# A two-layer diffusion backbone step: fill rows and caches after the first norm, rotary tables loaded apart, the last expert rows added in one PSUM group, rotary keys in four column groups, queries in 128-column tiles

## The chip, the cores and the metric

The program runs on one core of a Trainium2 chip. The time is device microseconds (us) of one execution, from the host's call to its end; the profile gives beside it the span from the first to the last instruction. Everything is computed in float32. Of the engines, TensorE (PE) multiplies matrices and writes into eight PSUM banks, VectorE (DVE) and ScalarE (ACT) do elementwise work and move PSUM contents to SBUF, GpSimd (POOL) helps and issues DMAs, and SyncE (SP) issues the stream of weights. A DMA is spread over 16 DMA engines, which serve several queues: q1 is the one that SP fills, q0 the one of POOL, q10 the one of ACT.

## What is computed

128 context tokens and 256 latent tokens (384 in all) pass through two layers. Cut to what the change touches:

```
for l in range(2):
    h   = rms_norm(x, n1) * (1 + sc1) + sh1        # sc1, sh1 from silu(c) @ w_mod
    # mixer A: 8 query heads, 2 key heads of 64, rotary on the latent tokens
    # mixer B: q_b = rms_norm(qra) @ b_wq -> 8 heads of 64 (no rotary) + 32 (rotary)
    #          one rotary key of 32 columns, k_rope = kra, shared by the 8 heads
    #          latent tokens also read the cached keys and values of 128 past tokens
    # mixer C: gated linear recurrence
    x   = x + g1 * (gated sum of the three) @ w_out
    h   = rms_norm(x, n2) * (1 + sc2) + sh2
    x   = x + g2 * sum over a token's 2 of 16 experts of (weight * expert(h))
y = rms_norm(x, final_g)
```

## The kernel before

Activations lie transposed: a tile `xT` of 128 partitions, 8 blocks (j) of the model width, and 384 tokens, which are three token tiles t. Weights come as slabs of 128 x 4096 numbers (2 MB), issued by SP in one fixed order (`slab_order`); four ring slots and, for the experts, four more hold them. SP issues slab i once the slab that lay in its slot was read. The order starts m0, m1, m2, m3 (modulation weights), qa, kv, m4, qr, m5, bwq, m6, bwkv, ic; the experts come as eg, eu (up) and ed (down) slabs for a pair of experts at a time, and the last of a layer are ed14 and ed15, followed in layer 0 by qa and kv of layer 1.

Every engine has its own program in code order; a wait on a semaphore holds back all that stands behind it. `made(name, key)` is the wait for a result, `freed_by(key)` for a bank's reader, `full(key)` for a bank's matmuls.

**Start.** SP issues the small inputs (`cv`, `con`, `par`, `lbl`, `fing`, semaphore `dma_con`), m0, the tokens `xT`, m1 to m3 and the mask `lmask` (`dma_mask`). `con` holds identity and ones matrices and, at columns CA, SA, CB, SB, four rotary tables of 256 columns. POOL at the same time issues three copies of 1 MB from a zero half of a weight slab into the DRAM buffer `ybuf` (blanks, L2067) and four loads of cached keys and values (`kcT`, `vc`, `ckvcT`, `krcT`, L2068 to L2071). PE multiplies c by m0 to m3 (`first_rows`, L1030), ACT squares the tokens, PE sums them (`norm`, L1005, in four column groups of 32), DVE makes `hT`, and PE begins the qa projection (L1140).

**Projections.** `project` runs 8 matmuls of 128 columns over 384 tokens (helper `gemm`, L995). The rotary key kr is 8 such matmuls of 32 output rows into partitions 64 to 95 (ACT copies them to `krT`, L1515, DVE rotates them, POOL copies them to all heads, L2075). The B queries are 8 heads x 3 matmuls with 96 output rows (ACT copies, L1532, into `qB`), rotated by DVE over all heads at once (L1800 to L1803). Then keys and values of B, and attention.

**Experts.** Where no expert has over 64 tokens (the case here), `pe_short` gathers each pair's rows with a matmul against a selection matrix, runs up, down, and sends the weighted-out rows of pairs 0 to 5 by an indirect DMA into `ybuf`, whose rows not written must be zero: hence the blanks. Pairs 6 (SENT) and 7 are not sent: `add_back(p)` multiplies their rows `yg` by the transposed weights `back` into one bank per j (L624), and DVE adds the bank to `xT` (L814). The rows sent come back as `ytok` (ACT issues the loads, L704), ACT scales the first of a token's two, DVE adds the second (L833, signal `ysum`), PE transposes the 24 blocks (L654), DVE adds them to `xT` (L845). In PE's program this stands before `down(7)` (L602) and `add_back(7)`.

Of the kernel before, what the change touches and what calls it, by code (L numbers as in the profile page):

```python
# [156 lines left out]
def program(nc, A, known):  # L157
# [5 lines left out]
    with ExitStack() as ctx:  # L163
# [363 lines left out]
        def pe_short(pe, l, cur):  # L527
# [118 lines left out]
            for t in range(TT):  # L646
                pe.wait_ge(*made("ysum" + W_, t))
                for g in range(2):
                    key = ("yt", l, t, g)
                    ps, reader = take(key)  # L650
                    pe.wait_ge(*reader)
                    for i in range(4):
                        j = 4 * g + i
                        mm = nc.tensor.transpose(ps[:, i * P:(i + 1) * P], ytok[:, t, 0, j * P:(j + 1) * P], con[:, IDN:IDN + P])  # L654
                    mm.then_inc(*fills(key))
# [80 lines left out]
        def dve_short(ve, l):  # L736
# [66 lines left out]
            def add_rows(p):  # L803

                for j in range(KT):
                    key = ("yb", l, p, j)
                    ve.wait_ge(*full(key))
                    if p == PAIRS - 1:
                        for t in range(TT):
                            ve.wait_ge(*freed_by(("yt", l, t, j // 4)))  # L810
                    elif p > SENT:
# [24 lines left out]
            for t in range(TT):  # L836
                cols, g2 = slice(t * P, (t + 1) * P), int(t > 0)
                for g in range(2):
                    key = ("yt", l, t, g)
                    for j in range(4 * g, 4 * g + 4):  # L840
                        ve.wait_ge(*freed_by(("yb", l, PAIRS - 2, j)))
                    ve.wait_ge(*full(key))
                    for i in range(4):
                        j = 4 * g + i
                        ins = V.scalar_tensor_tensor(xT[:, j, cols], held(key)[:, i * P:(i + 1) * P], mod[:, l, 5 * KT + j, g2:g2 + 1], xT[:, j, cols],  # L845
                                                     ALU.mult, ALU.add)
                    ins.then_inc(*frees(key))
# [129 lines left out]
        def _(pe):  # L977
# [147 lines left out]
            for l in range(DEPTH):  # L1125
# [35 lines left out]
                gemm(("kr", l), ps[NOPE:NOPE + ROPE, 0:T], [(kr[:, k, 0:ROPE], hT[:, k, :]) for k in range(KT)])  # L1161
# [14 lines left out]
                for h in range(HEADS):  # L1176
                    ps, reader = take(("qb", l, h))
# [3 lines left out]
                closes(("qb", l, HEADS - 1))  # L1181
# [262 lines left out]
        def _(sc):  # L1444
# [53 lines left out]
            for l in range(DEPTH):  # L1498
# [16 lines left out]
                nc.scalar.activation(krT[NOPE:NOPE + ROPE, 0:T], ps[NOPE:NOPE + ROPE, 0:T], ACT.Copy).then_inc(*frees(("kr", l)))  # L1515
# [13 lines left out]
                for h in range(HEADS):  # L1529
                    sc.wait_ge(*full(("qb", l, h)))  # L1530
                    ps = held(("qb", l, h))
                    nc.scalar.activation(qB[0:QB_W, h, :], ps[0:QB_W, 0:T], ACT.Copy, scale=SCALE_B).then_inc(*frees(("qb", l, h)))  # L1532
# [174 lines left out]
        def _(ve):  # L1707
# [112 lines left out]
            for l in range(DEPTH):  # L1820
# [26 lines left out]
                ve.wait_ge(*freed_by(("qb", l, HEADS - 1)))  # L1847
# [203 lines left out]
        def _(po):  # L2051
# [10 lines left out]
            for l in range(DEPTH):  # L2062
                if l:
                    po.wait_ge(*made("x_ready", (l, 1, KT - 1)))
                blank = A["W"][index_of[l, "qc0"], :, SLAB // 2:SLAB].rearrange("p (k d) -> p k d", k=2)
                for t in range(TT):
                    po.dma_start(ybuf[l][2 * P * t:2 * P * (t + 1), :].rearrange("(p k) d -> p k d", k=2), blank).then_inc(dma_blank, 16)  # L2067
# [116 lines left out]
def lay_out(inputs):  # L2184
# [17 lines left out]
    for i, (l, name, size) in enumerate(order):  # L2202
# [11 lines left out]
        elif name == "bwq":  # L2214
            s = rows(x["b_wq"][l])
# [74 lines left out]
```

## Time and profile before

| | us |
|---|---|
| median of 3 runs | 1783.08 (1781.46 to 1783.73) |
| profiled execution | 1783.4 |
| its span | 1781.2 |
| PE busy | 1654.0 (93%) |
| DVE busy | 828.1 (46%) |
| DMA queue q1, share of 16 engines | 47.0% |

A matmul in float32 stands as two records in the profile, a transpose as one, so "x16" is 8 matmuls. A pair such as "start, duration" gives us from the span's start. What stands in brackets is the idle time of the engine before the row and what ended it. The span is 2.2 us shorter than the execution's time.

### The profile page before, as it was taken

To read this page: it belongs to the slowest core of one execution; us is meant where nothing else is said; L and a number is where in the kernel's file an instruction comes from. 1 tells how busy PE (TensorE), PEld (TensorE's weight loads), DVE (VectorE), ACT (ScalarE), POOL (GpSimd) and SP (SyncE) were. 2 spreads that over 40 slices of the span, in tenths; PEclk is the share of its full clock that TensorE was granted. 3 is DMA by queue.
4 is the path that set the end of the run, shared out by engine and by line. 5 is a ranking of instruction groups with operands and counts; after the bars stand their busy time and mean duration, and the time that the engine had idled before them with its cause. 6 is when DMAs were issued, how large, how long until landed. Compare 5 with 4: busy or idle time off the path is not lost.

```text
span 1781.2 us, 25697 instructions
## 1 busy us (share of the span) xinstructions
PE 1654.0 (93%) x10194; PEld 945.4 (53%) x10194; DVE 828.1 (46%) x1868; ACT 434.9 (24%) x1007; POOL 254.1 (14%) x334
## 2 busy tenths in 40 slices
PE   3999999999999979999889999999998997999996
PEld 1655656665556655444346465565665664555443
DVE  0455754767765530011255574658575553110114
ACT  2125613323320041011112462232332003110102
POOL 1000004607500000000000000452461000000000
PEclk8999999999999989999999999999999998999998
DMA  9425014143154628999952300411414652599992
GB/s 378 189 98 195 1 45 174 49 186 123 42 203 188 283 95 362 414 426 428 426 200 74 145 1 30 189 49 72 190 49 195 236 215 116 229 415 428 427 426 123
DMA packets 30510, 361.44 MB, mean 203 GB/s; under 512 B 4296, under 2 KB 5672, under 8 KB 7728
## 3 DMA queue, kind: packets, MB, share of 16 engines
q1 hardware_dynamic: 26416, 341.29, 47.0%
q0 software_dynamic: 3104, 12.13, 1.8%
q10 hardware_dynamic: 864, 6.29, 0.9%
q8 instruction: 85, 1.39, 0.3%
q14 instruction: 41, 0.34, 0.1%
HBM read 352.42 MB, written 15.24 MB: 206 GB/s over the span
## 4 chain that ended last, share of the span: by engine, by line
PE 81%; DMA 9%; DVE 6%; issue 3%; ACT 1%; SPq 0%; DVEq 0%; ACTq 0%; POOLq 0%
PE bank L995 46%; PE bank L573 9%; PE bank L602 5%; PE bank L544 5%; DMA sb_slabs<-in_W 5%; DMA sb_arena<-ybuf 3%; PE bank L1140 2%; PE bank L1308 2%; PE bank L1254 2%; PE bank L1053 2%; PE bank L1237 1%; DMA ybuf<-sb_tmp,sb_idx 1%; PE bank L1079 1%; PE bank L1395 1%; PE bank L1343 1%
## 5 line engine op out<-in xcount | busy, mean ns | idle before, releaser
L995 PE MATMUL bank<-sb_arena,sb_slabs 128*128 128x384 f32 (+3 forms) x2016 | 685.9, 496 | 5.1 <-ACT sb_arena L1666 5.1
L995 PEld LDWEIGHTS bank<-sb_arena,sb_slabs 128*128 128x128 f32 (+2 forms) x2016 | 375.4, 190 | 270.7 <-issue 46.3
L1748 DVE SCALAR_TENSOR_TENSOR sb_arena<-sb_slabs,sb_cv,sb_arena 128x512 f32<-128x512 f32 x238 | 159.1, 747 | 0.0
L2096 POOL DMA_INDIRECT ybuf<-sb_tmp,sb_idx x12 | 11.8, 987 | 734.7 <-ACT sb_arena L696 734.7
L573 PE MATMUL bank<-sb_slabs,sb_arena 128*64 128x512 f32 x512 | 112.4, 594 | 4.0 <-DMA sb_slabs<-in_W 4.0
L573 PE MATMUL bank<-sb_arena 128*64 128x512 f32 x512 | 112.4, 594 | 0.3 <-issue 0.3
L544 PEld LDWEIGHTS bank<-sb_arena 128*128 128x128 f32 x768 | 91.0, 199 | 18.1 <-issue 11.4
L544 PE MATMUL bank<-sb_arena 128*128 128x128 f32 x768 | 94.0, 285 | 6.4 <-DVE sb_arena L748 6.4
L1724 DVE RECIPROCAL sb_arena<-sb_arena 128x384 f32<-128x384 f32 x22 | 56.1, 2550 | 92.2 <-ACT sb_arena L1468 92.2
L433 POOL TENSOR_TENSOR sb_arena<-sb_arena 64x256 f32<-64x256 f32 x84 | 70.2, 835 | 196.0 <-DVE sb_arena L1926 190.4
L1626 ACT ACTIVATE sb_arena<-sb_arena 64x256 f32<-64x256 f32 x168 | 70.7, 421 | 81.3 <-DVE sb_arena L438 70.7
L995 PE MATMUL bank<-sb_tmp,sb_slabs 128*128 128x384 f32 x256 | 84.0, 488 | 2.6 <-issue 2.6
L438 POOL TENSOR_TENSOR sb_arena<-sb_arena 64x256 f32<-64x256 f32 x84 | 69.9, 832 | 86.2 <-ACT sb_arena L1626 86.1
L573 PEld LDWEIGHTS bank<-sb_slabs,sb_arena 128*64 128x64 f32 x512 | 37.6, 137 | 74.2 <-issue 74.2
L573 PEld LDWEIGHTS bank<-sb_arena 128*64 128x64 f32 x512 | 37.7, 137 | 68.2 <-issue 68.2
L995 PEld LDWEIGHTS bank<-sb_tmp,sb_slabs 128*128 128x128 f32 x256 | 48.2, 190 | 36.1 <-issue 3.7
L438 DVE TENSOR_TENSOR sb_arena<-sb_arena 64x256 f32<-64x256 f32 x84 | 65.9, 784 | 0.0
L674 ACT ACTIVATE sb_arena<-bank 128x512 f32<-128x512 f32 x32 | 19.1, 597 | 183.2 <-PE bank L544 183.2
L775 DVE TENSOR_TENSOR sb_arena<-sb_arena,bank 128x512 f32<-128x512 f32 x16 | 11.0, 688 | 113.2 <-PE bank L573 113.2
L443 DVE TENSOR_TENSOR sb_arena<-sb_arena 64x256 f32<-64x256 f32 x84 | 62.3, 741 | 2.5
L443 POOL TENSOR_TENSOR sb_arena<-sb_arena 64x256 f32<-64x256 f32 x84 | 59.6, 710 | 5.7
L602 PE MATMUL bank<-sb_slabs,sb_arena 128*64 128x512 f32 x256 | 58.9, 613 | 0.0
(229 smaller groups left out, 1824.8 us busy)
## 6 DMA issues: line engine op xcount, KB each, us to landing
sb_slabs<-in_W SPq DMA_DIRECT2D x108, 2048.0 KB, 13.3
sb_arena<-in_W SPq DMA_DIRECT2D x48, 2048.0 KB, 18.1
ybuf<-in_W POOLq DMA_DIRECT2D x6, 1024.0 KB, 13.4
sb_slabs<-in_W SPq DMA_DIRECT2D x6, 1024.0 KB, 7.6
sb_arena<-ybuf ACTq DMA_DIRECT2D x6, 1024.0 KB, 19.4
sb_slabs<-in_W SPq DMA_DIRECT2D x2, 1152.0 KB, 10.5
sb_xT<-in_xT SPq DMA_DIRECT2D x1, 1536.0 KB, 22.2
out_y<-sb_arena SPq DMA_DIRECT2D x2, 768.0 KB, 3.3
```

The costliest lines, as they stand in the source:

```text
L433: E.tensor_tensor(halves(Ql[n][r], b, qs), halves(qd[r, :, cols], b, qs), halves(decay, b, qs), ALU.mult).then_inc(*signal(f"lev_{tag}", ( ...
L438: E.tensor_tensor(halves(Kl[n + 1][r], b, ks), halves(keys_at(n, cols)[r], b, ks), halves(decay, b, qs, edge), ALU.mult)\
L443: step(E.tensor_tensor(halves(Pp[r], b, qs), halves(decay, b, qs), halves(decay, b, ks, edge), ALU.mult))
L544: mm = nc.tensor.matmul(ps[:, i * P:(i + 1) * P], lhsT=htok[:, t, c * P:(c + 1) * P], rhs=pick[:, p % 3, t, :], start=(t == 0), stop=(t == ...
L573: mm = nc.tensor.matmul(ps[half, :], lhsT=hg[:, k, half], rhs=w[i][:, k, :], start=(k == 0), stop=(k == KT - 1))
L602: mm = nc.tensor.matmul(ps[n][half, :], lhsT=actT[:, f, half], rhs=w[i][:, f, n * 512:(n + 1) * 512], start=(f == 0), stop=(f == FT - 1))
L995: mm = nc.tensor.matmul(out, lhsT=w, rhs=a, start=(i == 0), stop=(i == n - 1))
L1053: mm = nc.tensor.matmul(ps[:, 2 * c + g:2 * c + g + 1], lhsT=sums_of[l, i][:, g, c * P:(c + 1) * P], rhs=con[:, ONES:ONES + 1], start=True ...
L1140: mm = nc.tensor.matmul(banks[c][:, 0:T], lhsT=tile(l, "qa", c)[:, k, :], rhs=hT[:, k, :], start=(k == 0), stop=(k == KT - 1))
L1626: nc.scalar.activation(halves(Kl[n][r], b, qs), halves(keys_at(n - 1, cols)[r], b, qs), ACT.Copy)\
L1724: step(V.reciprocal(std[:, s, :], std[:, s, :]))
L1748: ins = V.scalar_tensor_tensor(sums[:, g, 0:n], w[:, k, 0:n], cv[:, 2 * k + g:2 * k + g + 1], sums[:, g, 0:n], ALU.mult, ALU.add)
```

## The change

Five edits.

1. The rotary tables leave the first load of `con`; they are loaded after `lmask`, on the same semaphore, whose wait becomes 32.
2. POOL issues the four cache loads in layer 0 only when the first norm's last block is made, and the blanks, in both layers, only after its copy of the rotary key.
3. kr becomes 32 matmuls of 32 x 96, four side by side in the four column groups; ACT copies four pieces of 32 x 96.
4. `bwq` is laid out anew on the host: first the 8 heads' rotary columns, then the others. Six full tiles of 128 (QBT) replace eight of 96; the first two (QBR) hold the rotary parts. ACT copies 4 or 2 pieces per tile, 16 in all, and DVE's rotation waits for the second tile alone.
5. The 24 transposes and their 24 additions go. `down(7)` and `add_back(7)` follow `turn(7)` at once, and in each bank of `add_back(7)` three matmuls of `ytok` against the identity are added to the product; DVE adds the sum once.

```
 def add_back(p):
+    last = p == PAIRS - 1
     pe.wait_ge(*made("rows_out", (l, p)))
     pe.wait_ge(*freed_by(("bk", l, p)))
+    if last:
+        for t in range(TT):
+            pe.wait_ge(*made("ysum" + W_, t))
     for j in range(KT):
...
-        mm = nc.tensor.matmul(ps[:, 0:T], lhsT=yg[:, p % 2, j * P:(j + 1) * P], rhs=back[:, p % 2, :], start=True, stop=True)
+        mm = nc.tensor.matmul(ps[:, 0:T], lhsT=yg[:, p % 2, j * P:(j + 1) * P], rhs=back[:, p % 2, :], start=True, stop=not last)
+        if last:
+            for t in range(TT):
+                mm = nc.tensor.matmul(ps[:, t * P:(t + 1) * P], lhsT=ytok[:, t, 0, j * P:(j + 1) * P], rhs=con[:, IDN:IDN + P],
+                                      start=False, stop=(t == TT - 1))
         mm.then_inc(*fills(key))
...
     turn(PAIRS - 1)
-    for t in range(TT):
-        pe.wait_ge(*made("ysum" + W_, t))
...
-                mm = nc.tensor.transpose(ps[:, i * P:(i + 1) * P], ytok[:, t, 0, j * P:(j + 1) * P], con[:, IDN:IDN + P])
...
     down(PAIRS - 1)
     add_back(PAIRS - 1)
...
-    gemm(("kr", l), ps[NOPE:NOPE + ROPE, 0:T], [(kr[:, k, 0:ROPE], hT[:, k, :]) for k in range(KT)])
+    for k in range(KT):
+        for q in range(4):
+            mm = nc.tensor.matmul(ps[ROPE * q:ROPE * (q + 1), 0:QUARTER], lhsT=kr[:, k, 0:ROPE],
+                                  rhs=hT[:, k, q * QUARTER:(q + 1) * QUARTER], start=(k == 0), stop=(k == KT - 1))
...
-    for h in range(HEADS):
+    for c in range(QBT):
...
-        gemm(("qb", l, h), ps[0:QB_W, 0:T], [(w[:, k, h * QB_W:(h + 1) * QB_W], qr[:, k, :]) for k in range(QT)])
+        gemm(("qb", l, c), ps[:, 0:T], [(w[:, k, c * P:(c + 1) * P], qr[:, k, :]) for k in range(QT)])
...
+        if c < QBR:
+            for i in range(4):
+                ins = nc.scalar.activation(qB[NOPE:QB_W, 4 * c + i, :], ps[ROPE * i:ROPE * (i + 1), 0:T], ACT.Copy, scale=SCALE_B)
+        else:
+            for i in range(2):
+                ins = nc.scalar.activation(qB[0:NOPE, 2 * (c - QBR) + i, :], ps[NOPE * i:NOPE * (i + 1), 0:T], ACT.Copy, scale=SCALE_B)
...
-    ve.wait_ge(*freed_by(("qb", l, HEADS - 1)))
+    ve.wait_ge(*freed_by(("qb", l, QBR - 1)))
...
     for l in range(DEPTH):
         if l:
             po.wait_ge(*made("x_ready", (l, 1, KT - 1)))
+        else:
+            po.wait_ge(*made("h_ready", (0, 1, KT - 1)))
...
         if i == NEXT - 1:
             sp.dma_start(region[:, REGION - MASKS:], A["lmask"]).then_inc(dma_mask, 16)
+            sp.dma_start(con[:, CA:NCON], A["con"][:, CA:NCON]).then_inc(dma_mask, 16)
```

How POOL's own program stands at its start, before the change (`ybuf` rows are the blanks, `in_kcT` to `in_krcT` the caches, COPY the rotary key's spreading, `in_s` the recurrence's states):

```order
6 L2067 DMA ybuf<-in_W 128x2048 x3
7 L2068 DMA sb_arena<-in_kcT 128x2x128
8 L2069 DMA sb_arena<-in_vc 128x128
9 L2070 DMA sb_arena<-in_ckvcT 128x2x128
10 L2071 DMA sb_arena<-in_krcT 32x128
11 L2075 COPY sb_arena<-sb_arena 32x4096
12 L2079 DMA sb_arena<-in_s 64x512
```

And with the change:

```order
6 L2065 DMA sb_arena<-in_kcT 128x2x128
7 L2066 DMA sb_arena<-in_vc 128x128
8 L2067 DMA sb_arena<-in_ckvcT 128x2x128
9 L2068 DMA sb_arena<-in_krcT 32x128
10 L2072 COPY sb_arena<-sb_arena 32x4096
11 L2075 DMA ybuf<-in_W 128x2048 x3
12 L2079 DMA sb_arena<-in_s 64x512
```

The three blanks moved from the head of the queue to behind the copy. On PE, from the rotary key (first row) to the B queries (last row) of layer 0, before:

```order
14 L995 MATMUL bank<-sb_arena,sb_slabs 32x384 x8
15 L995 MATMUL bank<-sb_arena,sb_slabs 128x384 x32
16 L1079 MATMUL bank<-sb_tmp,sb_con 128x384 x3
17 L995 MATMUL bank<-sb_arena,sb_slabs 128x384 x8
18 L1030 MATMUL bank<-sb_slabs,sb_cv 32x512 x8
19 L1079 MATMUL bank<-sb_tmp,sb_con 128x384 x2
20 L995 MATMUL bank<-sb_arena,sb_slabs 96x384 x24
```

and with the change:

```order
14 L1148 MATMUL bank<-sb_arena,sb_slabs 32x96 x32
15 L980 MATMUL bank<-sb_arena,sb_slabs 128x384 x32
16 L1064 MATMUL bank<-sb_tmp,sb_con 128x384 x3
17 L980 MATMUL bank<-sb_arena,sb_slabs 128x384 x8
18 L1015 MATMUL bank<-sb_slabs,sb_cv 32x512 x8
19 L1064 MATMUL bank<-sb_tmp,sb_con 128x384 x2
20 L980 MATMUL bank<-sb_arena,sb_slabs 128x384 x18
```

Nothing moved there; the first row's shape and the last row's shape and count are new. On PE at the end of layer 0's experts (up of pair 7, weights transposed, activations transposed, `ytok` transposed, down of pair 7, rows added back), before:

```order
270 L573 MATMUL bank<-sb_arena 64x512 x16
271 L573 MATMUL bank<-sb_slabs,sb_arena 64x512 x16
272 L613 MATMUL bank<-sb_con,sb_arena 128x128 x3
273 L583 MATMUL bank<-sb_con,sb_arena 128x128 x4
274 L654 MATMUL bank<-sb_con,sb_arena 128x128 x24
275 L602 MATMUL bank<-sb_slabs,sb_arena 64x512 x16
276 L624 MATMUL bank<-sb_arena,sb_tmp 128x384 x8
```

and with the change (the last two rows come eight times in turn):

```order
270 L575 MATMUL bank<-sb_arena 64x512 x16
271 L575 MATMUL bank<-sb_slabs,sb_arena 64x512 x16
272 L615 MATMUL bank<-sb_con,sb_arena 128x128 x3
273 L585 MATMUL bank<-sb_con,sb_arena 128x128 x4
274 L604 MATMUL bank<-sb_slabs,sb_arena 64x512 x16
275 L630 MATMUL bank<-sb_arena,sb_tmp 128x384
276 L633 MATMUL bank<-sb_con,sb_arena 128x128 x3
```

The transposes went from ahead of down, and 24 matmuls against the identity came in behind it.

## Rows read from the trace of the kernel before

**Rows 1.** The page: the chain that ended last, shares of the span by engine.
```profile
PE 81%; DMA 9%; DVE 6%; issue 3%; ACT 1%; SPq 0%; DVEq 0%; ACTq 0%; POOLq 0%
```

**Rows 2.** The chain in order of time: start us, us, what.
```profile
4.63 26.58 DMA sb_slabs<-in_W
31.25 3.64 PE bank L1030 x16
...
79.01 5.36 PE bank L1153 x48
...
113.07 5.16 PE bank L995 x16
...
121.57 15.48 PE bank L995 x48
...
705.62 7.02 PE bank L602 x32
```

**Rows 3.** DMA issues, 0 to 50 us: size of one, median us to landing.
```profile
sb_slabs<-in_W SPq DMA_DIRECT2D x8, 2048.0 KB, 19.8
ybuf<-in_W POOLq DMA_DIRECT2D x3, 1024.0 KB, 10.9
...
sb_cv<-in_cv SPq DMA_DIRECT2D x1, 23.0 KB, 1.7
...
sb_fing<-in_fing SPq DMA_DIRECT2D x1, 4.0 KB, 14.1
```

**Rows 4.** Stretches: us, engines' busy us (count), PEclk, DMA share, GB/s.
```profile
10.00:15.00 5.00, 0.00 (x0) 0.00 (x0) 0.00 (x0) 0.00 (x0) 0.00 (x0) 1.00 0.91 281
...
35.00:40.00 5.00, 5.00 (x80) 4.31 (x84) 0.00 (x0) 4.98 (x10) 0.00 (x0) 0.55 1.03 428
```

**Rows 5.** Timeline of the start: start us, us, engine, line, operation, idle before.
```profile
22.76 3.41 PE L1030 MATMUL bank<-sb_slabs,sb_cv 128*32 128x512 f32 x16 [22.76 <-DMA sb_slabs<-in_W]
...
48.70 22.57 PE L1140 MATMUL bank<-sb_arena,sb_slabs 128*128 128x384 f32 x64 [1.85 <-DVE sb_arena L1787]
```

**Rows 6.** DMA issues, 26 to 27 us: the qa slab.
```profile
sb_slabs<-in_W SPq DMA_DIRECT2D x1, 2048.0 KB, 20.6
```

**Rows 7.** Timeline of the projections, layer 0.
```profile
90.33 0.48 ACT L1515 ACTIVATE sb_arena<-bank 32x384 f32<-32x384 f32 x1 [3.68 <-PE bank L995]
...
104.84 3.59 POOL L2075 COPY sb_arena<-sb_arena 32x4096 f32<-32x4096 f32 x1 [99.27 <-DVE sb_arena L1803]
...
120.14 19.94 SPq L2127 DMA_DIRECT2D sb_slabs<-in_W  x3
...
127.41 0.49 ACT L1532 ACTIVATE sb_arena<-bank 96x384 f32<-96x384 f32 x1 [1.45 <-PE bank L995]
```

**Rows 8.** Timeline of the end of layer 0's experts, and the next norm.
```profile
882.20 0.60 ACT L683 ACTIVATE sb_arena<-bank 128x512 f32<-128x512 f32 x1 [0.53 <-PE bank L583]
...
891.92 1.28 DVE L833 SCALAR_TENSOR_TENSOR sb_arena<-sb_arena 128x1024 f32<-128x1024 f32 x1 [5.50 <-ACT sb_arena L710]
...
895.16 7.59 PE L602 MATMUL bank<-sb_slabs,sb_arena 128*64 128x512 f32 x32
...
903.91 5.43 PE L624 MATMUL bank<-sb_arena,sb_tmp 128*128 128x384 f32 x16 [1.16 <-ACT sb_arena L696]
...
904.86 5.29 DVE L814 SCALAR_TENSOR_TENSOR sb_xT<-bank,sb_mod,sb_xT 128x128 f32<-128x128 f32 x16 [1.29 <-PE bank L624]
...
910.21 1.53 PE L1005 MATMUL bank<-sb_tmp,sb_con 128*32 128x96 f32 x64 [0.87 <-DVE sb_xT L814]
```

**Rows 9.** DMA issues at 852.4 us: slab ed15 of layer 0.
```profile
sb_slabs<-in_W SPq DMA_DIRECT2D x1, 2048.0 KB, 35.8
```

**Rows 10.** DMA issues at 1711.95 us: slab ed15 of layer 1.
```profile
sb_slabs<-in_W SPq DMA_DIRECT2D x1, 2048.0 KB, 37.2
```

**Rows 11.** Timeline of the end of layer 1's experts.
```profile
1753.00 8.74 PE L602 MATMUL bank<-sb_slabs,sb_arena 128*64 128x512 f32 x32
...
1763.85 5.29 DVE L814 SCALAR_TENSOR_TENSOR sb_xT<-bank,sb_mod,sb_xT 128x128 f32<-128x128 f32 x16 [1.29 <-PE bank L624]
```

More of the change, by code:

```diff
@@ L44 @@
 QT, CT = Q_RANK // P, KV_RANK // P
+QBT = HEADS * QB_W // P
+QBR = HEADS * ROPE // P
 BW = 512
@@ L645, in pe_short @@
             turn(PAIRS - 1)
-            for t in range(TT):
-                pe.wait_ge(*made("ysum" + W_, t))
[L648 to L653, printed above, removed]
-                        mm = nc.tensor.transpose(ps[:, i * P:(i + 1) * P], ytok[:, t, 0, j * P:(j + 1) * P], con[:, IDN:IDN + P])
-                    mm.then_inc(*fills(key))
             down(PAIRS - 1)
@@ L807, in add_rows @@
                     ve.wait_ge(*full(key))
[L808 to L811, printed above, removed]
+                    if p > SENT:
                         ve.wait_ge(*freed_by(("yb", l, p - 1, j)))
@@ L835, in dve_short @@
             ve.wait_ge(*freed_by(("mod", l, NMOD - 1)))
[L836 to L847, printed above, removed]
             rows_out(PAIRS - 1)
@@ L1160, in _ @@
                     pe.wait_ge(*reader)
-                gemm(("kr", l), ps[NOPE:NOPE + ROPE, 0:T], [(kr[:, k, 0:ROPE], hT[:, k, :]) for k in range(KT)])
+                for k in range(KT):
+                    for q in range(4):
+                        mm = nc.tensor.matmul(ps[ROPE * q:ROPE * (q + 1), 0:QUARTER], lhsT=kr[:, k, 0:ROPE],
+                                              rhs=hT[:, k, q * QUARTER:(q + 1) * QUARTER], start=(k == 0), stop=(k == KT - 1))
+                mm.then_inc(*fills(("kr", l)))
                 project(l, "kv", 3, ("qr", l, 0), last=True)
@@ L1175, in _ @@
                     pe.wait_ge(*made("normed", (f"qr{c}", l)))
-                for h in range(HEADS):
-                    ps, reader = take(("qb", l, h))
+                for c in range(QBT):
+                    ps, reader = take(("qb", l, c))
                     if reader:
                         pe.wait_ge(*reader)
-                    gemm(("qb", l, h), ps[0:QB_W, 0:T], [(w[:, k, h * QB_W:(h + 1) * QB_W], qr[:, k, :]) for k in range(QT)])
-                closes(("qb", l, HEADS - 1))
+                    gemm(("qb", l, c), ps[:, 0:T], [(w[:, k, c * P:(c + 1) * P], qr[:, k, :]) for k in range(QT)])
+                closes(("qb", l, QBT - 1))
                 if l == 0:
@@ L1514, in _ @@
                 ps = held(("kr", l))
-                nc.scalar.activation(krT[NOPE:NOPE + ROPE, 0:T], ps[NOPE:NOPE + ROPE, 0:T], ACT.Copy).then_inc(*frees(("kr", l)))
+                for q in range(4):
+                    ins = nc.scalar.activation(krT[NOPE:NOPE + ROPE, q * QUARTER:(q + 1) * QUARTER], ps[ROPE * q:ROPE * (q + 1), 0:QUARTER], ACT.Copy)
+                ins.then_inc(*frees(("kr", l)))
                 for c in range(QT):
@@ L1528, in _ @@
                         nc.scalar.activation(keysA[HD * r:HD * r + HD, j, 0:T], knT[HD * j:HD * j + HD, :], ACT.Copy).then_inc(*signal("dup", (l, 2 * j + r)))
[L1529 to L1532, printed above, removed]
+                for c in range(QBT):
+                    sc.wait_ge(*full(("qb", l, c)))
+                    ps = held(("qb", l, c))
+                    if c < QBR:
[4 more added lines that the diff above has]
+                            ins = nc.scalar.activation(qB[0:NOPE, 2 * (c - QBR) + i, :], ps[NOPE * i:NOPE * (i + 1), 0:T], ACT.Copy, scale=SCALE_B)
+                    ins.then_inc(*frees(("qb", l, c)))
                 if l == 0:
@@ L2075, in _ @@
                 G.tensor_copy(keysB[rows, :, :], krT[rows, :].unsqueeze(1).broadcast_to([ROPE, HEADS, KEYS])).then_inc(*signal("kr_copied", l))
+                blank = A["W"][index_of[l, "qc0"], :, SLAB // 2:SLAB].rearrange("p (k d) -> p k d", k=2)
+                for t in range(TT):
+                    po.dma_start(ybuf[l][2 * P * t:2 * P * (t + 1), :].rearrange("(p k) d -> p k d", k=2), blank).then_inc(dma_blank, 16)
                 po.wait_ge(*made("o_ready", (l, 1)))
@@ L2101, in _ @@
         def _(sp):
-            for dst, name in ((cv[:, :], "cv"), (con[:, :], "con"), (par[:, :, :], "par"), (lbl[:, :, :], "lbl"), (fing[:, :], "fing")):
-                sp.dma_start(dst, A[name]).then_inc(dma_con, 16)
+            for dst, src in ((cv[:, :], A["cv"]), (con[:, 0:CA], A["con"][:, 0:CA]), (par[:, :, :], A["par"]), (lbl[:, :, :], A["lbl"]),
+                             (fing[:, :], A["fing"])):
+                sp.dma_start(dst, src).then_inc(dma_con, 16)
             for i, (l, name, size) in enumerate(order):
@@ L2214, in lay_out @@
         elif name == "bwq":
-            s = rows(x["b_wq"][l])
+            w = x["b_wq"][l].reshape(Q_RANK, HEADS, QB_W)
+            s = rows(np.concatenate([w[:, :, NOPE:].reshape(Q_RANK, HEADS * ROPE), w[:, :, :NOPE].reshape(Q_RANK, HEADS * NOPE)], 1))
         elif name == "bwkv":
```

10 lines of the change are left out of this document (4 added, 6 removed).

## The prediction

> **What bounds the kernel now.** The page first: PE holds 81% of the chain that ended last, DMA 9% [rows 1]. So work taken from PE counts in full where PE runs without a gap, and a load that arrives earlier counts where the chain names a DMA. I then read the chain in order of time for those places, the timeline around each, and the DMA issues for what was in flight. Three places touch the change.
>
> At the start the chain is a load: slab m1, issued at 4.63, is waited for until 31.25 [rows 2]. Behind it PE, ACT and DVE follow each other to the first projection at 48.70 [rows 5]. From there to the attention the chain is PE without a gap worth naming, in both layers, and kr and the B queries lie in it. The end of each layer's experts is a mixture: a DMA gives back `ytok`, PE transposes it, runs down and `add_back`, and DVE adds to `xT` at its own pace [rows 8, 11].
>
> **Start: 11.8 us.** The DMA engines are full from 5 us on, at 428 GB/s in an ordinary stretch [rows 4]. Out of the bytes ahead of m1 the change takes the blanks, 3 x 1024 KB, the four caches, 336 KB by their shapes, and the rotary tables, 128 x 1024 numbers, 512 KB: 3920 KB or 4.01 MB, 9.4 us at that rate [rows 3, 4]. That is the lower bound. More goes than bytes: `fing`, 4 KB, landed 14.1 us after its issue, `cv`, 23 KB on an empty queue, in 1.7, and the stretch from 10 to 15 us ran at 281 GB/s [rows 3, 4]. The small loads of q1 were drawn out between the large packets of q0, and m0 stands behind them. For the upper bound I count the bytes that stay ahead of m1's end: 23 + 336 (`con`, 672 columns) + 252 (`par`) + 12 + 2048 + 1536 + 2048 = 6255 KB, 6.40 MB, 15.0 us. From 2.4 us, where `cv`, issued at 0.74, had landed, m1 would land at 17.4, 13.8 us earlier [rows 2, 3]. But SP issues one DMA after the other: m1 is its eighth and goes out at 4.63, so m0, the sixth, at about 3.5. With data from about 5.0, 5632 KB in 13.5 us and 0.6 us to the signal m1 lands at 19.1, 12.1 earlier. I take 11.8, a little under.
>
> The Trainium skill (DMA: Bandwidth & Descriptors, Queues, rings and completion order) says that each DMA engine goes round between the queues that it has work for, a packet at a time. The trace agrees: a 4 KB load took 14.1 us beside the blanks. Without that rule the term would be the 9.4 us of bytes. The same page's Specifications give about 358 GB/s as the HBM limit of a core; by it the bytes would be worth 11.2 us, but the rows show 428.
>
> What is late next? m2, m3, `xT` all stand behind the same bytes and shift with m1. m0 landed at 22.76 and `first_rows` took 3.41 [rows 5]; it moves too. The qa slab, issued at 26.2, landed 20.6 us later, 46.8, against PE's start at 48.70 [rows 6, 5]: 1.9 us of slack. The tables (512 KB, 1.2 us) now go ahead of it, so 0.7 remains: not late, by little. The caches, at about 44 us, are needed by POOL's copy at 104.84 - 12 = 93, the tables by the first rotation at about 69. The blanks now start behind that copy, at about 108.4 on the old scale; POOL has nothing to do after it until attention ends, SP issues nothing for 12 us, and they need 3.15 MB, 7.4 us. SP's next slabs, m6 and bwkv, go out at 120.14 [rows 7], 3.6 us earlier with kr; they meet for 1 or 2 us at most, and bwkv is needed only behind the queries' 11.6 us. In layer 1 the blanks leave the stretch after 910 us, where nobody waited. Zero for both.
>
> **Rotary key: 7.2 us.** Eight matmuls over 384 tokens cost 5.16 us (16 records, [rows 2]); with 32 output rows the pace is the same. 32 matmuls of 32 x 96 in four column groups are just what `norm` does: 64 records in 1.53 us [rows 8]. So 3.6 us in each layer, 7.2 in all. ACT pays four small copies for one of 0.48 and idled 3.68 before it [rows 7]. Next late would be DVE's rotations of qa and ka, which end before POOL's copy at 104.84 [rows 7]; what DVE needs next, the norm over qr, comes from PE behind 113.07 - 3.6, so PE stays the one waited for.
>
> **B queries: 7.7 us.** 24 matmuls took 15.48 us [rows 2]; 18 of the same 384 columns take 18/24 of it, 11.61. 3.87 per layer. ACT: 16 copies at up to 0.49 are 7.8 us against PE's 11.6, and it idled 1.45 of 1.94 us per head [rows 7]; each tile of four copies costs 1.5 to 2.0 us against 1.94. Hidden, if narrowly for the first two. In layer 0 DVE's rotation still waits for a modulation bank that PE fills behind the queries, so it moves with PE; in layer 1 it starts some 10 us earlier, and attention, which starts on PE's scores, gains nothing more.
>
> **End of the experts: 4.5 us.** Removed from PE's path are 8 of 24 transposes and the place of down(7) behind `ysum`. What down(7) then waits for is slab ed15: issued 852.38, landed 35.8 us later, 888.2; in layer 1 1711.95 + 37.2 = 1749.15 [rows 9, 10]. The stream is saturated there, so this doesn't move. Layer 0: PE idles from 882.8 [rows 8] to 888.3, 5.5 us. Down takes 7.02 where PE had no wait before it [rows 2]; after the waits of layer 1 it took 8.74 [rows 11], after those of layer 0 7.59 [rows 8]. I take 8.7. Down ends at 897.0; DVE's `ysum` is done at 893.2, in time [rows 8]. From down's end (902.75) to add_back's first matmul (903.91) are 1.16 us, so it starts at 898.2. Then PE, not DVE, sets the pace: per block j one matmul of 384 (0.32) and three of 128 x 128; the latter have a row of the same shape, 48 records in 5.36, 0.112 each [rows 2], so 0.67. In sum 0.99 x 8 = 8.0 us, where DVE paced 5.29 [rows 8]. The last block is full at 906.1, DVE needs 0.8 more: 906.9 against 910.15, a gain of 3.2. Layer 1 by the same steps: 1749.2 + 8.7 + 1.16 + 8.0 + 0.8 = 1767.9 against 1769.14, 1.3. Together 4.5. Bounds: nothing at all, if the identity matmuls cost two fifths more than their like; 14.2, if ed15 were no hindrance (`ysum` at 893.2, then 1.2 + 8.0 + 0.8, makes 7.0 in layer 0, and 7.2 in layer 1).
>
> **Sum.** 11.8 + 7.2 + 7.7 + 4.5 = 31.2 off the profiled 1783.4 (the span and 2.2 around it): 1752.2. The profiled execution is 0.3 above the median, which I leave.
>
> **Rivals.**
> - *The tail gives nothing.* ed15 holds down(7), PE's longer add_back eats what is left. For it: in layer 1 only 1.3 us are left by my sum. Against: layer 0's 3.2. 1756.7. 14%.
> - *The tail gives all*, because the slab stream ends earlier than I read. Against: both landings stand in rows. 1742.5. 6%.
> - *The start gives 8 us or less*, because qa comes late behind tables and mask (0.7 us of slack) or the issues are slow. 1756. 12%.
> - *The column groups don't run side by side, or ACT's 16 copies set the pace*: 7.2 gone: 1759.4. Against: the same shape runs so in `norm`. 5%.
> - *Slower.* The granted clock. From 35 to 40 us PE stood at 0.55 of full [rows 4], mostly at 1.2 GHz, after it had waited for m1. Where loads come earlier, PE's pattern of work and waiting in front of qa changes; if the clock stayed at the lower level, each us of PE's work would cost one more, and from 31.2 us of such work on (qa's 22.57 and the next 9) the kernel would be slower than before. At 40 us it would be 1792. Against: by qa PE works without a gap, and qa's 22.57 us are near the 20.7 of 64 records at 5.16 per 16 [rows 5, 2]. 2%.
>
> **How the numbers follow.** My forecast, 1752.2, has 61%. Its own bounds are 13.8 against 9.4 at the start and some 3 us at the tail, so 1747 to 1758. With the tail's and the start's rivals inside, 8 in 10 lie between 1746.5 and 1758.5. A measurement of this kernel can tell about 0.2%, 3.6 us: faster 0.97, same 0.01, slower 0.02.
>
> **What would show it.** m1's first matmul near 19.5 instead of 31.25, `fing` in some 2 to 4 us, qa at about 37. 64 records of the new kr shape in about 1.5 us. 36 records for the queries in 11.6, without gaps from ACT. PE idle some 5.5 us in front of down(7), ended by a slab's DMA; 64 records in about 8.0 us for add_back(7), with DVE waiting for PE. I am wrong on the start if anything but m1 stands first in its chain, and on the tail if down(7) starts right behind `turn`.

## The result: 1763.18 us, 1.2% faster, and 11 us short of the forecast

| | before | changed |
|---|---|---|
| median, us | 1782.62 (1781.46 to 1783.73, 4 runs) | 1763.18 (1760.05 to 1764.47, 4 runs) |
| profiled execution, its span | 1783.4, 1781.2 | 1762.96, 1761.2 |
| ratio of the runs, as recorded | | 0.9882, 95% interval 0.986 to 0.9903 |

(The quotient of the two medians shown is 0.9891.) Faster was right, 1752.2 (1746.5 to 1758.5) was not. To see where the 11 us are, I cut both profiled executions, and later those of the experiments, at ten rows of PE's timeline into eleven stretches. "Saved" is before less changed, "forecast" what the prediction had saved there (key and queries, 14.9 us, halved between the layers). The last column but one is the changed kernel run once more (e12), the last the best version (e10).

| stretch, us | before | changed | saved | forecast | e12 | e10 |
|---|---|---|---|---|---|---|
| start to the first kr row | 84.95 | 73.72 | 11.2 | 11.8 | 74.93 | 73.18 |
| kr to the first scores | 71.24 | 63.56 | 7.7 | 7.5 | 63.55 | 63.55 |
| attention, layer 0 | 66.15 | 67.37 | -1.2 | 0 | 69.03 | 66.18 |
| to the first gather | 434.55 | 436.36 | -1.8 | 0 | 434.92 | 436.31 |
| experts, to the next norm | 253.32 | 254.26 | -0.9 | 3.2 | 254.19 | 249.05 |
| norm and qa, layer 1 | 40.22 | 42.13 | -1.9 | 0 | 41.96 | 40.16 |
| kr to the first scores | 63.92 | 56.22 | 7.7 | 7.5 | 56.22 | 56.22 |
| attention, layer 1 | 67.14 | 65.36 | 1.8 | 0 | 65.38 | 65.39 |
| to the first gather | 434.67 | 434.99 | -0.3 | 0 | 431.78 | 431.74 |
| experts, to the last norm | 253.04 | 255.07 | -2.0 | 1.3 | 255.28 | 248.90 |
| to the end | 12.04 | 12.11 | -0.1 | 0 | 12.12 | 12.10 |
| span | 1781.2 | 1761.2 | 20.0 | 31.2 | 1759.4 | 1742.8 |

Start, keys and queries gave 26.6 of the 26.7 us forecast. The two ends of the experts gave -3.0 instead of 4.5: 7.5 of the 11.2 us. The other 3.6 lie in stretches whose instructions the change leaves as they were.

### The profile after

The start, on the timeline (it answers to [rows 5] and the first lines of [rows 2]; columns as there):

```profile
11.49 3.64 PE L1015 MATMUL bank<-sb_slabs,sb_cv 128*32 128x512 f32 x16 [11.49 <-DMA sb_slabs<-in_W]
...
19.98 3.64 PE L1015 MATMUL bank<-sb_slabs,sb_cv 128*32 128x512 f32 x16 [4.85 <-DMA sb_slabs<-in_W]
...
37.45 22.60 PE L1125 MATMUL bank<-sb_arena,sb_slabs 128*128 128x384 f32 x64 [2.12 <-DMA sb_slabs<-in_W]
```

m1's first matmul stands at 19.98 instead of 31.25 (forecast 19.5), qa at 37.45 instead of 48.70 (forecast 37). It is now its slab that ends qa's wait, where 0.7 us of slack had been left: late by a hair. The DMA issues of the first 50 us answer to [rows 3]:

```profile
sb_slabs<-in_W SPq DMA_DIRECT2D x8, 2048.0 KB, 19.4
...
sb_con<-in_con SPq DMA_DIRECT2D x1, 512.0 KB, 26.2
...
sb_fing<-in_fing SPq DMA_DIRECT2D x1, 4.0 KB, 3.6
```

`fing` takes 3.6 us instead of 14.1. Keys and queries on the timeline, against [rows 2] and [rows 7]:

```profile
73.72 1.53 PE L1148 MATMUL bank<-sb_arena,sb_slabs 128*32 128x96 f32 x64
...
75.46 0.99 ACT L1506 ACTIVATE sb_arena<-bank 32x96 f32<-32x96 f32 x4
...
106.36 11.77 PE L980 MATMUL bank<-sb_arena,sb_slabs 128*128 128x384 f32 x36
...
116.24 0.98 ACT L1529 ACTIVATE sb_arena<-bank 64x384 f32<-64x384 f32 x2 [0.95 <-PE bank L980]
```

64 records in 1.53 us and 36 without a gap; ACT's two copies of a later tile take 0.98 and wait 0.95 for PE, so PE stays the one waited for. The end of layer 0's experts, against [rows 8]:

```profile
873.33 9.14 PE L604 MATMUL bank<-sb_slabs,sb_arena 128*64 128x512 f32 x32 [5.87 <-DMA sb_slabs<-in_W]
...
882.61 0.69 DVE L787 COPY sb_tmp<-bank 128x512 f32<-128x512 f32 x1 [7.47 <-PE bank L604]
...
883.65 0.91 PE L630 MATMUL bank<-sb_arena,sb_tmp 128*128 128x384 f32 x2 [1.18 <-ACT sb_arena L696]
...
884.40 0.83 PE L633 MATMUL bank<-sb_con,sb_arena 128*128 128x128 f32 x6
...
887.70 0.81 PE L630 MATMUL bank<-sb_arena,sb_tmp 128*128 128x384 f32 x2
...
887.90 0.74 DVE L811 SCALAR_TENSOR_TENSOR sb_xT<-bank,sb_mod,sb_xT 128x128 f32<-128x128 f32 x2 [0.57 <-PE bank L633]
...
889.01 0.81 PE L630 MATMUL bank<-sb_arena,sb_tmp 128*128 128x384 f32 x2
```

PE waits 5.87 us for slab ed15, as foreseen (forecast 5.5, counted from the end of ACT's copy, 0.6 us behind PE's own last row). down(7) then takes 9.14 (8.7). And a block of `add_back` comes every 1.31 us (887.70 to 889.01), with DVE waiting 0.57 for each: 10.8 us where I had 8.0. Layer 1 is alike:

```profile
1726.81 9.07 PE L604 MATMUL bank<-sb_slabs,sb_arena 128*64 128x512 f32 x32 [6.14 <-DMA sb_slabs<-in_W]
...
1737.42 0.91 PE L630 MATMUL bank<-sb_arena,sb_tmp 128*128 128x384 f32 x2 [1.54 <-ACT sb_arena L696]
```

A 384-column matmul of 128 x 128 is **two** records (x2 in each of these lines), 2 x 0.322 = 0.645 us by the 5.16 for 16 of [rows 2]; the identity matmuls are 6 x 0.112 = 0.67. Together 1.315, just the pace. In the forecast the first stands with 0.32.

### The profile page after: what moved, and what is told of

Read it like the earlier page. It is cut to its first block, busy times and chain, and to the rows that moved or that the text cites. A ratio compares the mean times of both kernels' runs of the same rounds, so it can differ in the third digit from the quotient of the medians.

```text
span 1761.2 us, 25868 instructions
## 1 busy us (share of the span) xinstructions
PE 1645.7 (93%) x10314; PEld 948.0 (54%) x10314; DVE 815.8 (46%) x1820; ACT 443.2 (25%) x1029; POOL 253.5 (14%) x334
## 3 DMA queue, kind: packets, MB, share of 16 engines
q8 instruction: 86, 1.41, 0.3%
## 4 chain that ended last, share of the span: by engine, by line
PE 83%; DMA 8%; DVE 6%; issue 3%; ACT 1%; SPq 0%; DVEq 0%; ACTq 0%
PE bank L980 45%; PE bank L575 10%; DMA sb_slabs<-in_W 8%; PE bank L604 5%; PE bank L546 5%; PE bank L1125 3%; PE bank L1298 2%; PE bank L1244 2%; PE bank L1038 2%; PE bank L1227 1%; PE bank L1064 1%; PE bank L1385 1%; DVE sb_arena L440 1%; PE bank L1333 1%; DVE sb_arena L445 1%
## 5 line engine op out<-in xcount | busy, mean ns | idle before, releaser
L980 PE MATMUL bank<-sb_arena,sb_slabs 128*128 128x384 f32 (+1 forms) x1960 | 668.9, 498 | 5.1 <-ACT sb_arena L1664 5.1
L980 PEld LDWEIGHTS bank<-sb_arena,sb_slabs 128*128 128x128 f32 x1960 | 371.4, 193 | 257.0 <-issue 24.5
```

Of the source, the lines that this page charges most:

```text
L980: mm = nc.tensor.matmul(out, lhsT=w, rhs=a, start=(i == 0), stop=(i == n - 1))
```

## The experiments

A "stretch" below is always a line of the table above; where two numbers stand for the experts, they are layer 0 and layer 1, from the first gather to the next norm. Two theories to begin with. **P**: the pace of 1.315 us per block makes the new tail slower than the old. **R**, the forecast's: the tail gains, and the missing 11 us went elsewhere. A third, **C**, came from the windows of the granted clock: what is left of the miss is where TensorE's clock falls after waits. Verdicts on a few us rest on the stretches of the profiled executions, since the executions of one kernel scatter by more than the terms in question; the medians stand beside them.

### e1: the changed kernel with the old tail

Edit 5 is undone, as the minus lines in the change's diff; nothing else differs.

> The changed kernel with edit 5 alone undone: transposes and their additions stand ahead of down(7) again. Theory P (pace): each block of add_back(7) costs PE a 384-column matmul of two records (2 x 0.322 = 0.645 us, 16 records in 5.16) and three identity matmuls (6 x 0.112 = 0.67), 1.315 in all, where I had counted the first with one record, 0.32; so the new tail is slower than the old, by 2.3 us in layer 0 and 2.5 in layer 1 (how the distance between the two profiled executions shrinks there). Undone, 1763.2 - 4.8 = 1758.4. Rival R (as forecast: the tail gains 4.5 and the missing 10.7 us were lost elsewhere, to the clock and in attention): 1763.2 + 4.5 = 1767.7.

1761.42 us (ratio to before 0.9889, 0.9872 to 0.9905). By the median this can't be told from the changed kernel; the profiled execution lost 2.7 us at the start (kr at 76.40). It lies between P's 1758.4 and R's 1767.7, somewhat nearer to P. By the stretches it can be told: 252.98 and 250.67 us from first gather to norm, against 254.26 and 255.07: 1.3 and 4.4 less, 5.7 in all where P had 4.8 and R had -4.5. R falls. P's size is met in part by luck: in layer 1 of this execution down(7) took 7.09 us instead of the 8.74 that it took with the same tail in the kernel before [rows 11].

### e2: no identity matmuls

```
-                mm = nc.tensor.matmul(ps[:, t * P:(t + 1) * P], lhsT=ytok[:, t, 0, j * P:(j + 1) * P], rhs=con[:, IDN:IDN + P],
-                                      start=False, stop=(t == TT - 1))
```

> The changed kernel without the 48 identity matmuls, so that the rows sent and loaded back are left out of the sum; all else stands where it stood. Theory P: a block then costs PE 0.645 us and DVE some 0.66, add_back(7) takes 5.3 instead of 10.5, 5.2 less in each layer: 1763.2 - 10.4 = 1752.8. If something else paced the tail (the waits ahead of it, DVE), it would give 3 us or less: 1760 or more.

1758.35 us (0.9867, 0.9845 to 0.9889). On the timeline:

```profile
884.14 5.43 PE L630 MATMUL bank<-sb_arena,sb_tmp 128*128 128x384 f32 x16 [1.18 <-ACT sb_arena L692]
...
885.09 5.29 DVE L807 SCALAR_TENSOR_TENSOR sb_xT<-bank,sb_mod,sb_xT 128x128 f32<-128x128 f32 x16 [1.29 <-PE bank L630]
```

Eight blocks in 5.43, as in [rows 8]. The stretches are 248.55 and 249.43, so 5.7 and 5.6 less than the changed kernel: P's 5.2 each, and a little. The median shows only half of the 10.4 expected (4.8, and 2.7 by the ratios, whose intervals overlap); the profiled span, 1753.1, shows 8.1, since attention 0 took 1.9 and the way to layer 1's first gather 2.9 more there, and other unedited stretches some 1.4 less.

### e3: the start alone, and e5: keys and queries alone

Both are the kernel before: e3 with edits 1 and 2, e5 with edits 3 and 4.

> The kernel before with edits 1 and 2 alone (tables and caches and blanks later). The start took 11.25 us less in the profiled executions (qa at 37.45 against 48.70). If the rest is untouched, 1782.6 - 11.3 = 1771.3. Rival: the blanks, now in the stretch of the queries, and the places where the clock falls after waits give some of it back, 2 to 3 us: 1774.

> The kernel before with edits 3 and 4 alone (keys in column groups, queries in full tiles). In the profiled executions of before and after, the keys took 3.8 us less and the queries 3.87 in each layer. Both alone should give 2 x 7.7 = 15.3 us: 1782.0 - 15.3 = 1766.7. Rival: without the gain at the start or with the old tail something else ends last behind them, a slab, and 4 us or more are lost: over 1770.

e3: 1773.61 us (0.9946, 0.9931 to 0.9961), 8.4 below before on its chip, 1781.96: nearer to the rival's 1774 than to 1771.3. e5: 1769.48 us (0.9921, 0.9893 to 0.9949), 15.3 below 1784.74. That the difference is the 15.3 expected, to the tenth, is luck, as the interval spans 9 to 19 us; the stretches of e5 show the 7.7 in each layer (63.56 and 56.22 against 71.24 and 63.92). In e3 kr began at 76.37, not 73.72: qa had begun at 38.84, and then the granted clock stood at 0.50 from 40 to 44 us. With the new start and nothing filled in, kr began between 73.67 and 76.40 in eight profiles (mean 75.1; one of them, e8, has the tables behind qa), with the old one between 83.34 and 86.91 in four (mean 85.4). 10.4 us on average up to kr, against my 11.8. Some of it is lost again in attention 0, whose instructions are the same in all:

```profile
156.19:222.34 66.15, 61.05 (x445) 40.94 (x441) 49.87 (x168) 43.79 (x146) 0.00 (x0) 0.97 0.17 65
137.28:204.65 67.37, 62.39 (x444) 42.00 (x440) 50.03 (x168) 43.79 (x146) 0.00 (x0) 0.95 0.16 63
138.48:207.51 69.03, 63.95 (x445) 43.22 (x441) 50.04 (x168) 43.91 (x146) 0.00 (x0) 0.93 0.16 62
```

These are before, changed and e12 (us, busy us and count of PE, PEld, DVE, ACT, POOL, then granted clock, DMA share, GB/s). The four profiles with the old start have 66.15 to 66.23 us there, the eight with the new one and nothing filled in 67.37 to 69.22 (mean 68.3). In the three rows the longer stretch has less granted clock; why the clock falls there more often is not shown. So the start is worth 10.4 - 2.1 = 8.3 us on average, which is e3's 8.4. Of the rival, then, the half on the clock holds. The other half, that the blanks in their new place disturb the queries, shows nowhere: in the changed kernel the 36 records took 11.61 us in the chain, as forecast.

### e9: the tail alone, and e11: the same, shifted

e9 is the kernel before with edit 5 alone. e11 adds, ahead of down(7):

```
+                if p == PAIRS - 1:
+                    for _ in range(32):
+                        nc.tensor.matmul(ps[0][:, 0:2], lhsT=con[:, IDN:IDN + P], rhs=con[:, 0:2], start=True, stop=True)
```

> The kernel before with edit 5 alone (no transposes; the last rows added in the banks of add_back(7)). Theory P (a block costs PE 1.315 us, not 0.99): 5 to 6 us slower, as undoing it in the changed kernel took 1.3 and 4.4 us off the stretches from the first gather to the next norm: 1782.0 + 5.5 = 1787.5. Rival R, the forecast on record: 4.5 us faster, 1777.5.

> The kernel before with edit 5 alone, as before (1796.3), and 32 matmuls of two columns, whose results nobody reads, in PE's wait ahead of down(7). They cost nothing there, but move all later instructions of PE by half of a 16 KB load of its program, if a record is one instruction of 64 bytes. Theory I: of the 11 us by which that kernel was slower than before, 4.7 were two stalls of PE in the middle of the norms (2.06 us at 915.43 and 2.64 at 1778.92, put down to issue, with a 16 KB instruction load beside them), and 1 or 2 more the low clock behind them; moved, the stalls go from the norms, and 5.5 us of pace are left: 1790. Rival: the stalls come from add_back's many short matmuls wherever the loads fall, and stay: 1796.

e9: 1796.29 us, slower than before by 11 (1.0059, 1.0036 to 1.0082). The sign is P's, the size is twice P's. The stretches to the norm, 254.83 and 254.85 against 253.32 and 253.04 of before, hold 3.3 of it. More lies in the two stretches behind them, 45.45 against 40.22 and 16.7 against 12.0 us, 9.9 in all (the others together are 2 less), and it begins in the norms themselves:

```profile
912.63 0.74 PE L988 MATMUL bank<-sb_tmp,sb_con 128*32 128x96 f32 x25 [1.03 <-DVE sb_xT L809]
915.43 1.82 PE L988 MATMUL bank<-sb_tmp,sb_con 128*32 128x96 f32 x39 [2.06 <-issue]
...
1775.75 0.54 PE L988 MATMUL bank<-sb_tmp,sb_con 128*32 128x96 f32 x16 [0.84 <-DVE sb_xT L809]
1778.92 2.15 PE L988 MATMUL bank<-sb_tmp,sb_con 128*32 128x96 f32 x48 [2.64 <-issue]
```

A norm that runs in 1.53 us in [rows 8] stands still in its middle, for 2.06 and 2.64 us, and waits for nothing that the profile shows as data. In the second of these waits the DMA engines moved two packets and nothing else (window 1776 to 1779):

```profile
q8 instruction: 1, 0.02, 2.7%
q14 instruction: 1, 0.01, 0.9%
```

All six such stalls, here and in the runs below, look alike: a 16 KB packet of q8 began 0.1 to 0.9 us before PE stopped, and PE went on 1.2 to 1.5 us after that packet had ended. I read it so that PE had run out of its program, which no run shows directly. The changed kernel has 86 such loads on q8, 1.41 MB, for 20,628 PE and PEld records. The Trainium skill (Advanced Engine Details and Errata, ISA Cache) has blocks of 16 KB with 256 instructions. An estimate from that page: a record has 64 bytes, all records 1.32 MB, and a block lasts for 128 records and their weight loads, which is a norm and the 64 records ahead of it, some 13 us here (883.65 to 896.80 in the changed kernel). The trace agrees with the size of a load; it doesn't show how many blocks are held.

e11 was to move the border by half a block: 1804.03 us (1.0101, 1.0081 to 1.0121). My 1790 was wrong, and I read it as follows. The added matmuls, expected to cost nothing, were not free:

```profile
883.87 13.24 PE L596 MATMUL bank<-sb_con 128*128 128x2 f32 x64 [0.78 <-ACT sb_arena L684]
897.04 9.30 PE L605 MATMUL bank<-sb_slabs,sb_arena 128*64 128x512 f32 x32
```

64 records of two columns took 0.207 us each, with the granted clock at 0.50 from 888 to 900 and PEld busy without a gap, so down(7) began at 897.04 instead of 890.94 in layer 0, and late in layer 1 too. The stall in layer 0's norm was gone (64 records in 1.53 us at 919.14), the one in the last norm stayed, 2.24 us. That fits a stall that goes with the place of the load in layer 0, and not in layer 1, so neither my theory nor the rival holds as a whole. What is shown is that the stall doesn't go by the work: of the 13 kernels profiled, with the same norms, e4 had 1.56 us of it, e6 1.58, e7 2.03, e9 4.7, e11 2.24, and before, the changed kernel (in both profiles), e1, e2, e3, e5, e8 and e10 none.

### e6 and e7: matmuls in PE's waits

In e6 four matmuls of 384 columns stand ahead of the wait for m1 and two ahead of qa; in e7 eight ahead of down(7)'s wait for ed15:

```
+                if p == PAIRS - 1:
+                    for _ in range(8):
+                        nc.tensor.matmul(ps[0][:, 0:T], lhsT=con[:, IDN:IDN + P], rhs=con[:, 0:T], start=True, stop=True)
```

> The changed kernel with matmuls whose results nobody reads in two waits of PE: four of 384 columns while it waits for slab m1, two ahead of the qa projection (in both layers). Theory C (the clock makes up what is left of the miss at the start): in the five executions with the new start that I have profiles of, the first row of kr came between 73.7 and 76.4 us, the same instructions each time, where a run of low granted clock lay in the first rows, in the norm, or in qa. With the waits filled, qa begins at about 37.4, where its slab lands, takes 21 us instead of 22.6, and kr begins at 72 to 73: 2 to 4 us less than the changed kernel, 1759 to 1761 against 1763. Rival: the clock falls by a schedule of its own, and the matmuls only stand in the way: 1763 or more.

> The changed kernel with eight matmuls of 384 columns, whose results nobody reads, in the 5.9 us in which PE waits for slab ed15 ahead of down(7), in both layers. Theory C: PE's clock stays at its upper level, and down(7) takes 7.1 to 7.4 us instead of 9.1: 1.7 to 2.0 us less in each layer, 3.4 to 4.0 in all, 1759.5. Rival: down(7) is slow for another reason (the slab's last packets still write beside it), and it stays at 9.1: 1763.

e7, layer 1:

```profile
1732.03 5.40 PE L598 MATMUL bank<-sb_con 128*128 128x384 f32 x16 [0.78 <-ACT sb_arena L686]
...
1737.36 7.09 PE L607 MATMUL bank<-sb_slabs,sb_arena 128*64 128x512 f32 x32
```

7.09 instead of 9.07, at the place of the same wait for the same slab, and 7.09 instead of 9.14 in layer 0: C holds for down(7). The windows say why. The changed kernel, layer 0 (columns as above, PEclk is the granted clock):

```profile
868.00:872.00 4.00, 0.00 (x0) 0.00 (x0) 2.48 (x2) 2.17 (x3) 0.00 (x0) 0.84 1.01 424
872.00:876.00 4.00, 2.67 (x8) 0.95 (x10) 1.28 (x1) 1.15 (x1) 0.00 (x0) 0.50 1.00 426
876.00:880.00 4.00, 4.00 (x18) 1.39 (x16) 0.00 (x0) 0.60 (x1) 0.00 (x0) 0.81 0.86 365
```

After 5.87 us without work PE stands at half of its clock, 1.2 instead of 2.4 GHz, for nearly the first 4 us of down(7). The Trainium skill (TensorE: Matmul & The Clock Gate, Part 1) says that the clock follows how busy PE has been, and that the point of change differs from run to run of one kernel. The runs agree on both: down(7) took 9.14 us behind the empty wait and 7.09 behind the filled one, and one and the same kernel had a granted clock of 0.95 in attention 0 in one profile and 0.93 in the other (e12).

The medians are 1761.00 us for e7 (0.9873, 0.9844 to 0.9902) and 1762.07 for e6 (0.9871, 0.9843 to 0.9899): against the changed kernel neither shows a gain (for e7 3.4 to 4.0 had been expected; its profiled execution, 1775.33 us, had a stall of 2.03 in the last norm). In e6 qa began at 37.97 and kr at 72.55, within the 72 to 73 expected, and the last norm had a stall of 1.58. The mechanism is shown by the rows; that it pays is not shown by these two. e6 and e10, which both fill the start's waits, are also the only two kernels with the new start whose attention 0 took 66.2 us as before (66.24 and 66.18); why filled waits at 17 and 36 us would help at 140 us is not shown.

### e4, e8, e10: a tail that does both

PE has 5.9 us of waiting ahead of ed15, and two of the three token tiles of `ytok` are summed in it. e4 transposes these two there, DVE adds them during down(7), and only the third goes into the banks:

```
             turn(PAIRS - 1)
+            for t in range(2):
+                pe.wait_ge(*made("ysum" + W_, t))
...
+                        mm = nc.tensor.transpose(ps[:, i * P:(i + 1) * P], ytok[:, t, 0, j * P:(j + 1) * P], con[:, IDN:IDN + P])
...
             down(PAIRS - 1)
...
-                        for t in range(TT):
+                        for t in range(2, TT):
```

e8 adds four matmuls of 384 columns in what is left of that wait, and loads the rotary tables behind qa; e10 adds e6's.

> The changed kernel, but the token tiles t = 0 and 1 of ytok are transposed ahead of down(7), in the 5.9 us in which PE waits for slab ed15, and added by DVE during down(7); only t = 2 is added in the banks. Theory P: a block costs 0.645 + 0.225 = 0.87 us, add_back(7) 7.0 instead of 10.5, 3.5 less in each layer: 1763.2 - 7.0 = 1756.2; if the transposes in the wait also keep the clock up, so that down(7) takes 7.6 as in the kernel before instead of 9.1, 3 us more: 1753.2. Rival R: DVE's 16 extra additions delay its copy of down's rows and ACT and DVE pace the tail, which gives nothing: 1763.

> Two token tiles transposed ahead of down(7) as in the run before (1756.2 us), with two more edits: four matmuls of 384 columns, whose results nobody reads, in what is left of the wait for ytok, and the rotary tables loaded behind the qa slab. Theory C: down(7), 8.05 and 7.35 us there, takes 7.1, so 1.2 us less in all; the tables' place gives 0 to 0.6 (in four of five profiles the qa projection waited for DVE, not for its slab). 1754.5. Rival: nothing, 1756.2, or a stall of PE inside a norm that the longer program moves to another place, 2 us more: 1758.

> The same, and with the matmuls nobody reads in the waits at the start and ahead of both qa projections. There kr began at 72.55 in the profile, against 73.7 to 76.4 without, and in layer 1 nothing stood out. 1 to 3 us less than without: 1752.5. Rival: the added matmuls stand in the way where a slab comes early: the same 1754.5.

> The changed kernel itself, once more, beside the others of this call, so that they can be compared on one chip: 1763.2 as before, with no stall over 0.3 us in a norm, and kr beginning between 73.7 and 76.4 us.

e4: 1756.17 us (0.985, 0.9831 to 0.987), P's number; the stretches are 248.80 and 248.72, as short as e2's, which leaves the work out. e8: 1751.55 (0.9822, 0.9797 to 0.9848), 3 less than expected. e10: **1748.45** (0.9797, 0.9779 to 0.9814), 4 less than expected, beside the changed kernel's 1761.17 (e12: 0.9856, 0.9834 to 0.9879) on the same chip. No execution of e10 is as long as the shortest of e12, so that gain is shown; e10 against e8 is not, their executions overlap (1744.59 to 1749.29 and 1747.50 to 1759.15). e12 itself came as expected, with kr at 74.93 and no stall. e10's tail:

```profile
864.18 2.75 PE L663 MATMUL bank<-sb_con 128*128 128x384 f32 x8
...
867.46 1.09 PE L668 MATMUL bank<-sb_con,sb_arena 128*128 128x128 f32 x8 [0.53 <-DVE sb_arena L847]
868.75 1.06 PE L668 MATMUL bank<-sb_con,sb_arena 128*128 128x128 f32 x8 [0.20 <-DVE sb_arena L847]
870.37 7.09 PE L604 MATMUL bank<-sb_slabs,sb_arena 128*64 128x512 f32 x32 [0.56 <-DMA sb_slabs<-in_W]
...
875.06 4.22 DVE L859 SCALAR_TENSOR_TENSOR sb_xT<-bank,sb_mod,sb_xT 128x128 f32<-128x128 f32 x16
879.20 0.68 DVE L801 COPY sb_tmp<-bank 128x512 f32<-128x512 f32 x1
...
881.40 6.82 DVE L828 SCALAR_TENSOR_TENSOR sb_xT<-bank,sb_mod,sb_xT 128x128 f32<-128x128 f32 x16 [1.51 <-PE bank L633]
```

The wait is filled, the clock is at 1.00 in every window from 860 to 880, down takes 7.09. A block of `add_back` costs 0.87 (0.645 + 0.225), as expected, and DVE's 16 early additions (4.22) end 1.8 us behind down's last matmul and delay its copy: the first thing to mend next.

## Why the prediction was wrong, and where it was right

- **Start, 11.8.** The mechanism held in each step: m1 at 19.98, `fing` in 3.6, slack of qa used up (the 0.6 us "to the signal" in the upper bound stand in no row). Measured 11.25 up to qa in the pair of profiles, 10.4 up to kr on average over twelve profiles, 8.3 with attention 0. What the step left out is PE's clock: the first kr row came up to 2.7 us later in one execution than in another, and attention 0 took 2.1 us more on average.
- **Rotary key 7.2 and queries 7.7.** Measured 7.7 per layer, 15.4 together against 14.9. Right.
- **End of the experts, 4.5.** This step failed. Its first half was right: ed15 ends PE's wait (5.5 forecast, 5.87 measured), add_back starts 1.2 to 1.5 behind down, PE paces and not DVE. The term "one matmul of 384 (0.32)" was mis-sized: 0.32 is one record, and the section on the profile before says, as the trace does, that a matmul has two. It costs 0.645, the block 1.315 and not 0.99, `add_back` 10.5 by these prices and 10.8 by the timeline, not 8.0: 2.8 us per layer, 5.6 of the 7.5. The 0.112 of the identity matmuls, for which I had kept a margin, was exact. Down in the cold took 0.4 more in each layer, ed15 came 0.9 later in layer 0. The true sign is the other one: over the profiles with the old tail (before, e1, e3, e5) and with the new (changed, e12, e6, e9) the stretches are 252.6 and 252.5 against 254.3 and 255.0 on average, so edit 5 costs about 4.2 us.
- **The sum.** With the record counted twice it would have been 31.2 - 5.2 = 26.0, 1757.4, inside the range. What is left is some 2 us more in the tails (down, ed15) and 3.6 us in stretches without an edit. In sum these scatter: in e12 they lose 0.4 to before, as the way to layer 1's first gather took 431.78. One of them is no mere scatter: attention 0 is longer in all eight profiles with the new start and unfilled waits. Norm and qa of layer 1 took 42.13 us (granted clock 0.96 from 898.5 to kr) against 40.22 (1.00), 41.96 in e12, and 40.15 and 40.16 in e6 and e10, which have two matmuls in the wait ahead of qa; but e5, with the old tail, took 42.01 too. So a part of the 3.6 us is C's; how much is not shown.
- **Rivals.** "The tail gives nothing" (1756.7) was nearest in mechanism, and stopped at zero. That 1759.4, the price of column groups or ACT in the way, is nearer in number is chance, as neither was in the way. A tail that costs was not among them, though its only margin was one price. The clock rival, priced at 40 us in one piece, comes in pieces of 1 to 3 us behind some of the waits.

## What to carry to other kernels

Check a price per record against the count of records of one matmul before multiplying: a row of the same shape in the stretch itself (here 5.43 us for eight matmuls, [rows 8]) gives it without any division. Work that is saved on one engine's instruction count, transposes and additions, is no saving where it lay in a wait; look first at who waits, then put into the wait what is ready by then. Where PE waits some us for a load ahead of a dense stretch, a few matmuls of full width in the wait are worth trying (9.1 to 7.09 us for down(7) here), as long as the next profile is read for a stall with the releaser issue.

## What the runs showed that I had not expected

- PE stalls for 1.56 to 2.64 us, by my reading for lack of program, in the middle of a norm of 64 short records behind an `add_back` of short ones, in 5 of 13 kernels. e9's 11 us loss is 3.3 us of pace and for the most part this and what follows it.
- A new start costs time 100 us later: attention 0 took 67.4 to 69.2 us instead of 66.2, at a lower granted clock, with the same instructions.
- 32 matmuls of two columns cost 13.24 us, more than eight of 384 columns (5.40), with the granted clock at 0.50 from 888 to 900 us: here small matmuls were no filler.
- In profiles of one and the same start the first kr row came at 73.72 (changed) or at 76.37 us (e3), with m0's first matmul at 11.49 and 11.31.
